# Regrouping the matmuls of a recurrent scan and pairing the value products of attention

**Trace summary.** How to read it: one execution, slowest core, us unless ns; L and a number is a source line. 1 busy time by engine, 2 the same in 40 slices (tenths; PEclk the granted TensorE clock), 3 DMA queues, 4 the chain that set the end, 5 groups by cost and what they waited for, 6 DMA issues and landing times.

```text
span 3677.6 us, 52012 instructions
## 1 busy us (share of the span) xinstructions
PE 3346.3 (91%) x21112; PEld 2756.8 (75%) x21112; DVE 1709.1 (46%) x2245; ACT 1296.1 (35%) x1878; POOL 196.3 (5%) x53
## 2 busy tenths in 40 slices
PE   5999989998999899999999999988689999786898
PEld 3787757554888688876537999977579999775698
DVE  2232358663333433333544555537645555375454
ACT  3222243553222322223234444443234443431343
POOL 0000022000000000000000000043000000430000
PEclk8999989999999999999989999989699999885999
DMA  6433411562222122212203444531025455210253
GB/s 269 172 126 137 173 57 68 186 227 80 93 101 91 69 103 92 101 71 103 80 1 137 177 158 173 182 115 59 1 104 183 149 183 181 106 59 1 93 182 115
DMA packets 60544, 437.30 MB, mean 119 GB/s; under 512 B 6608, under 2 KB 7888, under 8 KB 8016
## 3 DMA queue, kind: packets, MB, share of 16 engines
q1 hardware_dynamic: 59216, 424.70, 31.8%
q10 hardware_dynamic: 864, 5.80, 0.4%
q0 software_dynamic: 288, 4.29, 0.3%
HBM read 433.72 MB, written 1.05 MB: 118 GB/s over the span
## 4 chain that ended last, share of the span: by engine, by line
PE 82%; DVE 11%; ACT 4%; issue 1%; DMA 1%; POOL 0%; DVEq 0%; ACTq 0%; SPq 0%
PE bankV L522 27%; PE bankA L522 27%; PE bankA L455 7%; PE bankA L369 5%; PE bankV L455 4%; PE bankV L878 3%; PE bankA L901 2%; DVE arena L789 2%; PE bankA L890 1%; ACT arena L317 1%; DVE arena L417 1%; PE bankV L1558 1%; DVE arena L425 1%; DMA ring<-in_stream 1%; DVE arena L793 1%
## 5 line engine op out<-in xcount | busy, mean ns | idle before, releaser
L400 DVE TENSOR_TENSOR w_lo<-ring,w_hi 128x2048 fp32r<-128x2048 f32 x264 | 605.2, 2292 | 879.0 <-ACT w_hi L394 872.9
L394 ACT ACTIVATE w_hi<-ring 128x2048 fp32r<-128x2048 f32 x264 | 503.9, 1909 | 502.0 <-PE bankA L522 416.1
L522 PE MATMUL bankA<-h_hi,w_lo 128*128 128x256 f32 (+2 forms) x1408 | 472.7, 336 | 54.4 <-DVE h_lo L434 54.3
L522 PE MATMUL bankA<-h_lo,w_hi 128*128 128x256 f32 (+2 forms) x1408 | 463.1, 329 | 0.0
L522 PE MATMUL bankA<-h_hi,w_hi 128*128 128x256 f32 (+2 forms) x1408 | 462.9, 329 | 0.0
L522 PE MATMUL bankV<-h_hi,w_lo 128*128 128x256 f32 (+2 forms) x1408 | 456.1, 324 | 0.8 <-DVE w_lo L400 0.8
L522 PE MATMUL bankV<-h_hi,w_hi 128*128 128x256 f32 (+2 forms) x1408 | 454.3, 323 | 0.0
L522 PE MATMUL bankV<-h_lo,w_hi 128*128 128x256 f32 (+2 forms) x1408 | 454.3, 323 | 0.0
L522 PEld LDWEIGHTS bankA<-h_hi,w_lo 128*128 128x128 f32 (+1 forms) x1408 | 273.1, 194 | 99.6 <-issue 53.6
L522 PEld LDWEIGHTS bankA<-h_hi,w_hi 128*128 128x128 f32 (+1 forms) x1408 | 274.4, 195 | 21.4
L522 PEld LDWEIGHTS bankA<-h_lo,w_hi 128*128 128x128 f32 (+1 forms) x1408 | 274.9, 195 | 19.4
(11 more groups left out here) (271 smaller groups left out, 5176.1 us busy)
## 6 DMA issues: line engine op xcount, KB each, us to landing
ring<-in_stream SPq DMA_DIRECT2D x404, 1024.0 KB, 4.8
shared<-in_tab POOLq DMA_DIRECT2D x1, 2144.0 KB, 11.3
xT<-in_xT ACTq DMA_DIRECT2D x1, 2048.0 KB, 21.5
arena<-in_bias POOLq DMA_DIRECT2D x1, 2048.0 KB, 8.3
pk<-in_pack ACTq DMA_DIRECT2D x1, 1617.0 KB, 8.1
shared<-in_tab ACTq DMA_DIRECT2D x1, 1280.0 KB, 23.9
out<-hT SPq DMA_DIRECT2D x1, 1024.0 KB, 4.5
const<-in_const ACTq DMA_DIRECT2D x1, 449.0 KB, 11.3
```

Of the source, the lines that this page charges most:

```text
L394: act.eng.activation(w_hi[:, sp % 2, :], ring[:, c % WEIGHT_SLOTS, :], ACT.Copy).then_inc(hi_made, 1)
L400: v.eng.tensor_tensor(w_lo[:, sp % 2, :], ring[:, c % WEIGHT_SLOTS, :], w_hi[:, sp % 2, :].bitcast(F32), ALU.subtract).then_inc(used[c % W ...
L522: ins = pe.eng.matmul(out, l[wc], r, start=start and q == 0, stop=stop and q == 2)
```

**Old kernel.**

| what | value |
|---|---|
| time, median of 3 runs | 3687.42 us (3680.09 to 3687.55) |
| profiled execution: time, span | 3679.37 us, 3677.6 us |
| busy: TensorE, VectorE, ScalarE, GpSimd | 91%, 46%, 35%, 5% of the span |
| granted TensorE clock: 2530 to 2572 us, 2580 to 2600 us | 1.00, 0.50 |
| in a turn of the scan: state sum; three scalings | 0.36 us; 0.58 us |
| in a turn: output matmuls (64 x 64), group of 4 | each group 0.43 us after the last |
| first block, first attention, 660 to 810 us: TensorE, VectorE, ScalarE busy | 143.3, 99.7, 92.9 us of 150 |
| first block, second layer's attentions, 1850 to 1950 us: the same | 89.1, 51.3, 44.0 us of 100 |

**Task.**

```python
def gqa_attend(q, keyvals, sink=None):
    ...
    probs = joint_softmax(scores, sink_b)
    for p, (_, v, _) in zip(probs, keyvals):
        o = jnp.einsum('bhgqk,bkhd->bqhgd', p.astype(v.dtype), v)
        out = o if out is None else out + o
    return out.reshape(B, Q, H, d)

def _rwkv7_recurrence(r, decay, k, v, a, b):
    Bsz, T, H, N = r.shape
    def step(S, inp):
        r_t, w_t, k_t, v_t, a_t, b_t = inp
        sa = jnp.einsum('bhvk,bhk->bhv', S, a_t)
        S = S * w_t[:, :, None, :] + sa[..., None] * b_t[:, :, None, :] + v_t[..., None] * k_t[:, :, None, :]
        return S, jnp.einsum('bhvk,bhk->bhv', S, r_t)
    ...

# the second block's selection of 64 keys for each query, from index scores
_, idx = lax.top_k(score, topk)
```

**Modification.** The value products of two heads with 64 output rows each become one group of four units; their matmuls alternate between the upper and the lower half of a bank, and one ScalarE copy takes both:

```diff
-                    n = P * len(gs[g]["units"])
-                    r = gs[g]["rows"]
-                    for c, val in enumerate(gs[g]["vals"]):
-                        ins = pe.eng.matmul(bank[r, 0:n], val, W["pT"][:, g % 2, c, 0:n], start=c == 0,
-                                            stop=c == len(gs[g]["vals"]) - 1)
+                    last = len(gs[g]["heads"][0][1]) - 1
+                    for c in range(last + 1):
+                        for i, (r, vals) in enumerate(gs[g]["heads"]):
+                            ins = pe.eng.matmul(bank[r, 0:T], vals[c], W["pT"][:, g % 2, c, T * i:T * i + T], start=c == 0,
+                                                stop=c == last)
```

In level 1 TensorE makes the part of `U` that has no state in it for all chunks, and ScalarE copies it to `U0`. VectorE does one pick at the end of each of levels 3, 4 and 5:

```diff
                 if lev == 1:
+                    pe.wait_ge(freed["A"][tokens % 4], pe.frees(tokens))
+                    for tt in range(2):
+                        j = pe.take("A")
+                        pe.wait_ge(freed["A"][j % 4], pe.opens(j))
+                        for h in range(HEADS_R):
+                            for o in BLOCKS:
+                                ins = pe.eng.matmul(banks["A"][j % 4][o, 64 * h:64 * h + 64], prod[o, 2 * h + tt, 2, :],
+                                                    tok[o, 4 + tt, 64 * h:64 * h + 64], start=True, stop=True)
+                        ins.then_inc(full["A"][j % 4], 1)
                     pe.wait_ge(v_pe, pe.next(v_pe))
...
+                if lev >= 3:
+                    picks = vec_pick(v, picks, 1)
```

The turns on TensorE, and the outputs after them (there are four state buffers now in place of two, and `U` and `SA` have one half for each token tile):

```diff
+            for ci in range(T // RC):
+                tt, o = ci // 2, BLOCKS[ci % 2]
+                if ci:
+                    two_u = [pe.take("V") for _ in range(2)]
...
+                    pe.wait_ge(v_pe, pe.next(v_pe))
+                    for h in range(HEADS_R):
+                        j = two_u[h % 2]
+                        ins = pe.eng.matmul(banks["V"][j % 4][o, duo(h)], AR[half(h), h // 2, ci, 0, :], S[half(h), ci, duo(h)],
+                                            start=True, stop=True)
...
+                if ci < T // RC - 1:
+                    grow = pe.take("V")
+                    pe.wait_ge(freed["V"][grow % 4], pe.opens(grow))
+                    for h in range(HEADS_R):
+                        pe.eng.matmul(banks["V"][grow % 4][half(h), duo(h)], tok[o, 2 + tt, col(h)], tok[o, 4 + tt, col(h)],
+                                      start=h < 2, stop=False)
+                for i, h in enumerate((0, 2, 4, 1, 3, 5)):
+                    if ci and i in (0, 3):
+                        pe.wait_ge(freed["V"][two_u[h % 2] % 4], pe.frees(two_u[h % 2]))
+                    ins = pe.eng.matmul(banks["V"][j % 4][o, col(h)], XTh[o, 2 * h + tt, :], (U if ci else U0)[o, tt, col(h)],
+                                        start=True, stop=True)
...
+                if ci < T // RC - 1:
+                    for h in range(HEADS_R):
+                        ins = pe.eng.matmul(banks["V"][grow % 4][half(h), duo(h)], tok[o, tt, col(h)], SA[o, tt, col(h)],
+                                            start=False, stop=h >= HEADS_R - 2)
+                    ins.then_inc(full["V"][grow % 4], 1)
+            chunks = [pe.take("A") for _ in range(T // RC)]
...
+            for tt in range(2):
+                for h in range(0, HEADS_R, 2):
+                    for part, lhs in ((1, SA[:, tt]), (3, tok[:, 4 + tt])):
+                        for b, o in enumerate(BLOCKS):
+                            for hh in (h, h + 1):
+                                ins = pe.eng.matmul(banks["A"][chunks[2 * tt + b] % 4][half(hh), duo(hh)], lhs[o, col(hh)],
+                                                    prod[o, 2 * hh + tt, part, :], start=h == 0 and part == 1,
+                                                    stop=tt + b == 0 and h == HEADS_R - 2 and part == 3)
...
+            for ci in range(1, T // RC):
+                j = chunks[ci]
                 for h in range(HEADS_R):
+                    ins = pe.eng.matmul(banks["A"][j % 4][half(h), duo(h)], S[half(h), ci, duo(h)], AR[half(h), h // 2, ci, 1, :],
+                                        start=False, stop=h >= HEADS_R - 2)
                 ins.then_inc(full["A"][j % 4], 1)
```

The turns on VectorE (one pick at a time, after the additions of `U`, after the copy of `SA` and after the new state):

```diff
             for ci in range(T // RC):
...
+                if ci:
+                    for odd in range(2):
...
+                        E.tensor_tensor(U[o, tt, :].rearrange(by_head, e=64)[:, heads, :],
+                                        banks["V"][j % 4][o, 0:192].rearrange(by_head, e=64),
+                                        U0[o, tt, :].rearrange(by_head, e=64)[:, heads, :], ALU.add).then_inc(freed["V"][j % 4], 1)
+                        v.wait_ge(freed["V"][j % 4], v.frees(j))
+                    picks = vec_pick(v, picks, 1)
...
+                E.tensor_copy(SA[o, tt, :], banks["V"][j % 4][o, 0:384]).then_inc(freed["V"][j % 4], 1)
+                v.wait_ge(freed["V"][j % 4], v.frees(j))
+                picks = vec_pick(v, picks, 1)
                 if ci < T // RC - 1:
...
                     if ci:
+                        E.tensor_tensor(S[:, ci + 1, :], bank[:, 0:192], S[:, ci, :], ALU.add).then_inc(v_self, 1)
+                        v.wait_ge(v_self, v.next(v_self))
+                        src = S[:, ci + 1, :]
                     for t in range(3):
                         e = RC * ci + RC - 1
+                        ins = E.tensor_scalar(S[:, ci + 1, 64 * t:64 * t + 64], src[:, 64 * t:64 * t + 64], ec[:, t, e:e + 1], None, ALU.mult)
...
+                    picks = vec_pick(v, picks, 1)
```

More of the change, by code:

```diff
@@ L953, in act_att @@
                     act.wait_ge(full["A"][j % 4], act.fills(j))
-                    act.eng.activation(gs[g]["dst"], banks["A"][j % 4][gs[g]["rows"], 0:P * len(gs[g]["units"])],
+                    act.eng.activation(gs[g]["dst"], banks["A"][j % 4][:, 0:T],
                                        ACT.Copy).then_inc(freed["A"][j % 4], 1)
@@ L1054, in att0 @@
                 kts = range(4) if side == 0 else range(2, 4)
[L1055 to L1065, removed]
+                for t in range(4):
+                    r = slice(64 * (t // 2), 64 * (t // 2) + 64)
+                    units, heads = [], []
+                    for h in (2 * t, 2 * t + 1):
+                        for qt in range(2):
+                            q0 = T * side + P * qt
+                            units.append({"maps": [[(fm0[r, AQ + h % 4, q0:q0 + P], fm0[r, AK, k0:k0 + nk])]], "nk": nk,
+                                          "scale": 0.125, "sink": par("sink", h),
+                                          "mask": cat["amask"][:, qt * T:(qt + 1) * T] if side == 0 else None})
+                        heads.append((slice(64 * (h % 2), 64 * (h % 2) + 64), [vt0[:, kt, r] for kt in kts]))
+                    gs.append({"units": units, "heads": heads, "dst": yT[:, t, T * side:T * side + T]})
                 for h in range(4):
@@ L1072, in att0 @@
                         units.append({"maps": maps, "nk": nk, "scale": 0.125, "sink": None, "mask": None})
-                    gs.append({"units": units, "rows": slice(0, P), "dst": yT[:, 4 + h, T * side:T * side + T],
-                               "vals": [vt0[:, kt, 128 + 128 * h:256 + 128 * h] for kt in kts]})
+                    gs.append({"units": units, "dst": yT[:, 4 + h, T * side:T * side + T],
+                               "heads": [(slice(0, P), [vt0[:, kt, 128 + 128 * h:256 + 128 * h] for kt in kts])]})
             return gs
@@ L1082, in build @@
         vt1, f0 = room(f0, 4, 512)
-        bias1, _ = room(16000, 16, T)
+        bias1, _ = room(18176, 16, T)
         sq1, f1_ = room(f0, 2, 3 * TC)
@@ L1091, in build @@
         W1["pn"], g0 = room(g0, DEEP, TC)
-        W1["pT"], g0 = room(g0, 2, 4 * T)
+        W1["pT"], g0 = room(g0, 2, 4 * TC)
         W1["pT"] = W1["pT"].rearrange("p g (c q) -> p g c q", c=4)
         W1["st"], g0 = room(g0, DEEP, 8)
+        assert g0 <= 18176
         qn1 = hT[:, 0:2, :].rearrange("p a (b t) -> p (a b) t", b=2)
@@ L1121, in att1 @@
             gs = []
[L1122 to L1135, removed]
+            for t in range(4):
+                units, heads = [], []
+                for h in (2 * t, 2 * t + 1):
+                    o = slice(64 * (h % 2), 64 * (h % 2) + 64)
+                    for qt in range(2):
+                        q = slice(P * qt, P * qt + P)
+                        if which == 0:
+                            ro = slice(32 * (h % 4), 32 * (h % 4) + 32)
+                            units.append({"maps": [[(qn1[o, t, q], kn1[o, t, :]), (qr1[ro, h // 4, q], fm1[ro, KR, :])]],
+                                          "nk": TC, "scale": 96 ** -0.5, "sink": None, "mask": None})
+                        else:
+                            units.append({"maps": [[(fm1[o, DQ + t, q], fm1[o, DK + t, :])]], "nk": TC,
+                                          "scale": 0.125, "sink": None, "mask": bias1[:, 2 * h + qt, :]})
```

(109 more changed lines are left out.)

2 lines of the change are left out of this document (1 added, 1 removed).

**Outcome.** New time over old: 0.9894, so faster.

| | before | after |
|---|---|---|
| time, median | 3684.31 us (4 runs) | 3645.29 us (4 runs, 3640.36 to 3649.68) |
| ratio | | 0.9894 (95% interval 0.9882 to 0.9906) |
| profiled execution: time, span | 3679.37, 3677.6 us | 3645.37, 3643.5 us |

A forecast was written before the change was run, and what follows sets the result against it. It took the scan to be bound by a dependent chain between TensorE and VectorE, attention mostly by TensorE. Scan 26 us and attention 20 us gave 3687 - 46 = 3641 us; predicted 3640 us, range 3618 to 3661.

The forecast's parts named there:

- 26 us from the scan: Scan of both layers: 27 us stand against 40, so 13 us gained a layer, 26 us in all.
- 20 us from attention: Attention: value matmuls in pairs on the two column halves free 28 us of TensorE, counted as 20.
- the output matmuls as a cost that stood on the chain of every turn: Scan before the change: all of a turn's output matmuls must finish before the next turn may begin; a turn takes 10.6 us.
- 13 us were forecast: Scan, each layer: 40 us before and 27 us after the change, a gain of 13 us.
- The turns were put at 17.3 us: Scan's four turns in a layer: first about 3.2 us, middle ones 5.3 each, last 3.5; 17.3 us together.
- The outputs were put at 7.7 us: Scan's gathered outputs: 48 matmuls in pairs at 0.107 us (5.1 us), 18 more (2.0), copy and gaps (0.6).
- The 2 us added for the levels: Scan's levels: 2 us more for 24 products and their copies in the second level and picks in the last levels.
- the second layer was taken to gain what the first does: Scan: the first layer's gain of 13 us was counted for each layer, 26 us in all.
- The freed time on TensorE: Attention: 224 of 320 value matmuls, 0.26 us each, should cost half in pairs, which frees 28 us.
- softmax can bind instead: Attention: softmax and transposes can bind in place of TensorE, so 20 us were counted of the 28 freed.
- the forecast's way to end slower: Both attention stages: longer groups delay value products, TensorE falls to 1.2 GHz; 250 us 20% longer, near 3695 us; slower: 0.02.

**Why the prediction held, and which terms were off.**

The forecast was 3640 us; 3645.3 were measured, 39 us less than before and not 47. It had two terms: 26 us from the scan and 20 us from attention. Alone they measured 33.6 and 6.0 us. So the forecast came near partly by luck: one term was 7.6 us too small, the other 14 us too large.

**The main cause.** The gain comes from the scan: with the scan's part alone the kernel took 3653.1 us against 3686.7, 33.6 us less. Within it the new order of matmuls on TensorE carries the gain: with that order, but the picks in twos as before, 26.7 us were left, while the picks (VectorE's filler work between its copies) one by one in the old order gave nothing (3686.9 against 3685.2 us). Before, TensorE's list put the outputs of a chunk and the state-free sums of the next between the new state and the matmuls that need it: `U` could be copied 4.7 us after the state was ready, now it is added after 1.2 us. A turn went from 10.6 us to about 5.9, and to 7.2 to 7.5 with the picks still in twos.

**Scan, the mechanism.** The forecast took the output matmuls as a cost that stood on the chain of every turn. That was right of the order before, but not of what moving them brings: with the outputs put back inside the turns the kernel took 3646.2 us, with the sums put back 3641.6, both within the uncertainty of 3645.3. Only with both put back was time lost, 3655.4 us. TensorE waits about 1.3 us for the state in a new turn; one set of matmuls fits into that (the outputs but for 0.5 to 0.7 us a turn), and the second is paid in full. That accounts for 10.1 of the order's 26.7 us. The rest was not taken apart by runs; the traces say where it lies. With both sets put back, the later turns still take 8.2 to 8.5 us and not 10.6. `U` follows the state after 3.5 us and not 4.7, as the matmuls that read the state now alternate between two halves of the array: twelve instructions take 0.91 us where six of one half took 0.84 to 0.90. The rest of the turn is 1.2 us shorter, with single picks and with half of the products for the next state made ahead of the copy of `SA`. The first turn, up to the copy of `SA`, is 2.0 us shorter in the first layer, its sums being made in the levels and its clock higher (1.00 and not 0.76). The waits of TensorE for itself, which the new order no longer has within a turn, cannot be the main part of that rest: with the outputs or the sums put back one of them is back too, with both, both are.

**Scan, the size.** Per layer 13 us were forecast, 40 less 27. In the first layer's trace the scan, with the growth of the levels ahead of it, went from 40.4 to 26.8 us, 13.6 us less, but its parts missed both ways. The turns were put at 17.3 us and take 20.6, from one state to the next: the first 4.7 in place of 3.2, since VectorE was still at the last level's sums and its pick when the first `SA` stood in its bank, the middle ones 5.9 and 6.2 in place of 5.3, the last 3.9 in place of 3.5. The outputs were put at 7.7 us and take 5.1, because the 48 gathered matmuls take 2.84 us, 0.059 us each, and not the 0.107 us of a turn. The 2 us added for the levels were 1.0 (30.3 to 31.3 us). What the forecast lacked lies outside of this layer's scan: behind its last output copy the stretch became 1.3 us shorter (at a mean clock of 1.00 and not 0.78), and the second layer was taken to gain what the first does, but its stretch shrank by 19.6 us against 14.8. Its middle turns are no different (10.6 us before, 5.5 to 5.9 after). Its levels and its first turn had run at a lower clock before: the levels took 31.8 us at 0.95 before and 29.8 at 1.00 after, the first turn, up to the copy of `SA`, 5.6 us at 0.52 before and 2.5 at 1.00 after.

**Attention, the size, and the step that failed.** The freed time on TensorE was put at 28 us (half of 224 times 0.26 us, which gives 29) and cut to 20 because other engines could bind. With the pairing alone the kernel took 3680.7 us against 3686.7: 6.0 us. The first attention, with 96 of the 224 instructions, gained what the mechanism says: TensorE busy 12.3 us less and the stage 10.9 us shorter (157.7 to 146.8); all seven traces with the pairing agree within 0.3 us. In the second layer's two attentions, with the other 128, the value products became 9.5 us shorter too, but the stage did not: with the pairing undone there alone, the kernel took 3643.0 us, no more than the 3645.3 with it. The step that failed is this one: the forecast let the time taken off TensorE's matmuls come off the stage, at an unchanged clock. In the stage TensorE ran at a mean of 0.66 of full speed in place of 0.84, and the score matmuls, which the change leaves alone, took 77.5 us of it in place of 63.4. The reason given for the cut, that softmax can bind instead, is not seen: TensorE waits 8.4 to 9.4 us for the probabilities, 9.6 before. That its clock is its lower one, 1.2 GHz, in more of the stage was the forecast's way to end slower, by longer waits and in both attention stages, near 3695 us (its own terms give 3691: 3641 and 20% of 250). It happened in one of the two, and without a longer wait. What keeps the clock down was not settled: with the same groups of four units, but one head's value products after the other's, it stayed down as well (0.72, stage 134.0 us), with groups of one head it was back (0.83, 129.4 us), and one trace with the pairing had 0.69 and yet 128.4 us. So the groups of four units, without two matmuls side by side, are enough to lower it; why they do is open.

**What to carry to other kernels.**

In a chain that passes between two engines, look at what stands in an engine's list between the arrival of its input and the instruction that needs it; ask first how long the engine waits there anyway, for work that fits that wait costs next to nothing and moving it away brings as little (here less than the times could show), while the second piece is paid in full (here 10 us). Shortening the filler on the engine that waits (here the picks) gave nothing until the other engine's list had been put in order, and then some 5 us. And time saved on TensorE in a stage with partly filled matmuls may be lost again to its clock: compare the granted clock of the stage, and the time of matmuls that the change leaves alone, not only the busy time. And a forecast built on one trace of one stretch inherits its scatter: here the first layer's stretch was the shortest of six.

**What the runs showed of the hardware.**

- Of 64 x 64 matmuls in float32, four quadrants at a time were faster than two: 96 instructions (48 matmuls) took 2.84 us after the change, where pairs took 0.107 us a matmul in the turns before it at the same granted clock of 0.50, a factor of 1.8. The Trainium skill, "TensorEngine Tiling (Array Packing)", section "Overview", says that the array can work as four independent 64 x 64 tiles; this trace agrees. Under "Theoretical Speedup" the same page of the Trainium skill gives up to 2 times for a dimension of 64 or less; from pairs to fours the trace has 1.8.
- Of the matmuls that read the state, twelve instructions alternating between the two halves of the array's rows took 0.91 us, and six of one half alone 0.90 us, both at a granted clock of 0.50.
- With 128 x 64 matmuls on the two column halves, TensorE's busy time in the first attention fell from 151.0 to 138.7 us, at a mean granted clock of 0.99 and 0.98, and the stage by 10.9.
- TensorE's records can be without a gap while the clock is low. After the change, 1827.3 to 1871.7 us, most of it at 1.2 GHz:

```profile
1827.30:1871.70 44.40, 44.40 (x84) 15.17 (x83) 13.24 (x35) 11.56 (x26) 0.00 (x0) 0.54 0.00 0
```

  What ran there were scores with 64 and 32 rows, transposes and value products. A like stretch before, 1834.0 to 1868.0 us, had a mean of 0.65:

```profile
1834.00:1868.00 34.00, 34.00 (x71) 12.28 (x70) 10.69 (x29) 9.28 (x22) 0.00 (x0) 0.65 0.00 0
```

- The clock of a stage can fall by a change that leaves most of its matmuls as they were, and it does so in every run: with the second layer's value products in groups of four units the mean granted clock of a whole execution was 0.936 to 0.938, with groups of one head there 0.941 to 0.943.
